# Gated branch sums at the end of a mixer stage: all on VectorE, in quarters, with one weight split moved between them

## The diff under test

VectorE now does all twelve sums of a layer, quarter by quarter; GpSimd does none. `total(i, jj)` adds quarter jj of the i-th branch to the first one. The second branch is added after one weight split, before the third branch's merges; the third is added right behind each of its merges. Of the fourth branch two quarters are merged and added ahead of the lower part of the second `w_mix_out` unit, two behind it. `low(jj - 1)` stands between a quarter's merge and its sum. The filler products fall from 15 to 5.

```diff
--- before.py
+++ after.py
@@ -1032,7 +1032,7 @@
                                                    for k in range(2)])
                         ins.then_inc(s_pe, P("merge", m, jj, l))
                     P.mark("unit", u)
-                warm(15)
+                warm(5)
                 tok_out(hTv, "mixout", l, between=lambda: norm(L.mem, "mem", l), ready=("merged", l))
 
 
@@ -2437,10 +2437,16 @@
                 ve.wait_ge(s_pe, P["mix end", l])
 
 
-                unit()
+                def total(i, jj, *name):
+                    js = slice(2 * jj, 2 * jj + 2)
+                    tt(first[:, js, :], first[:, js, :], L.Gt[:, 8 * BRANCHES[i] + 2 * jj:8 * BRANCHES[i] + 2 * jj + 2, :], ADD, *name)
+
+                unit()
+                for jj in range(4):
+                    total(1, jj)
                 for jj in range(4):
                     merge(BRANCHES[2], jj)
-                unit()
+                    total(2, jj)
                 unit()
 
                 def low(jj):
@@ -2448,14 +2454,18 @@
                     ve.wait_ge(s_act, A["merged", jj, l])
                     stt(hTv[1][:, js, :], first[:, js, :], 0.5, hTv[0][:, js, :].bitcast(F32), MUL, SUB, "merged", jj, l, after=False)
 
-                for jj in range(4):
-                    js = slice(2 * jj, 2 * jj + 2)
-                    merge(BRANCHES[3], jj)
-                    ve.wait_ge(s_pool, G["sum", BRANCHES[2], jj, l])
-                    tt(first[:, js, :], first[:, js, :], L.Gt[:, 8 * BRANCHES[3] + 2 * jj:8 * BRANCHES[3] + 2 * jj + 2, :], ADD,
-                       "sum", jj, l)
-                    if jj:
-                        low(jj - 1)
+                merge(BRANCHES[3], 0)
+                total(3, 0, "sum", 0, l)
+                merge(BRANCHES[3], 1)
+                low(0)
+                total(3, 1, "sum", 1, l)
+                unit()
+                low(1)
+                merge(BRANCHES[3], 2)
+                total(3, 2, "sum", 2, l)
+                merge(BRANCHES[3], 3)
+                low(2)
+                total(3, 3, "sum", 3, l)
                 low(3)
                 unit()
                 unit()
@@ -2885,14 +2895,6 @@
                 gp.wait_ge(s_act, A["oT2", l])
                 gp.wait_ge(s_dve, V["mix end", l])
                 gp.dma_start(L.mem, mem_in.rearrange("b (t p) d -> p (b t) d", t=2)).then_inc(s_mem, 16)
-                first = L.Gt[:, 8 * BRANCHES[0]:8 * BRANCHES[0] + 8, :]
-                for m in BRANCHES[1:3]:
-                    for jj in range(4):
-                        js = slice(2 * jj, 2 * jj + 2)
-                        gp.wait_ge(s_dve, V["merge", m, jj, l])
-                        gp.wait_ge(s_pool, G.n)
-                        gp.tensor_tensor(first[:, js, :], first[:, js, :], L.Gt[:, 8 * m + 2 * jj:8 * m + 2 * jj + 2, :],
-                                         ADD).then_inc(s_pool, G("sum", m, jj, l))
                 gp.wait_ge(s_dve, V["mem", l, "xn", 1, 1])
                 gain(f"xa{l}")
                 post(L.gb, 7 * l)
```

## What the kernel has to compute

```python
for l in range(DEPTH):                      # DEPTH = 2
    ...
    gates = jax.nn.sigmoid(z_gate).reshape(B, S, N_BRANCHES, D_MODEL)
    branches = (o_nsa, o_ret, o_rwkv, o_conv)
    merged = gates[:, :, 0] * (branches[0] @ w_branch[l, 0])
    for m in range(1, N_BRANCHES):
        merged = merged + gates[:, :, m] * (branches[m] @ w_branch[l, m])
    x = x + rms_norm(merged @ w_mix_out[l], ln_mix_post[l])
    h = rms_norm(x, ln_xa_pre[l])
    mn = rms_norm(mem, ln_mem[l])
    x = x + rms_norm(cross_attention(h, mn, xa_wq[l], xa_wkv[l], xa_wo[l]), ln_xa_post[l])
    ...
```

## The kernel as it stood

| what | before |
|---|---|
| time, median of 3 runs | 1896.88 us |
| profiled execution, its own time | 1893.93 us |
| its span | 1892.0 us |
| busy share of PE, DVE, ACT, POOL | 95%, 54%, 42%, 4% |
| mean granted TensorE clock | 0.994 |
| granted clock, 303 to 327 us and 920 to 944 us | 1.00 |
| PE waiting for DVE `arena` L215 (transposes), in all | 6.5 us, 7 times, longest 1.1 us |
| GpSimd's eight sums, layer one and two (start, length) | 293.74, 18.05 us; 910.99, 18.06 us |
| DVE's second wait for GpSimd, layer one | 0.57 us |
| next start of the transposes of `mem`, layer one and two | 323.05 us; 940.32 us |

### One profiled run, no edit

The page is one execution under the profiler, slowest core; times in us unless marked ns, Lnnn a source line. Parts: engine busy times, 40 slices in busy tenths (PEclk is TensorE's granted clock), DMA queues, the critical chain, the costliest instruction groups (busy, mean ns, idle before and its releaser), DMA issues.

```text
span 1892.0 us, 26308 instructions
## 1 busy us (share of the span) xinstructions
PE 1805.5 (95%) x11168; PEld 1416.6 (75%) x11168; DVE 1020.0 (54%) x1293; ACT 795.9 (42%) x1157; POOL 72.9 (4%) x90
## 2 busy tenths in 40 slices
PE   7998999999999999899999999999889999999987
PEld 6998998887888899899888788888764444444432
DVE  4776638746666677663874665675662222221112
ACT  4653345555444565333555544454632222222211
POOL 0000014000000000001400000000000000000000
PEclk9999999999999999999999999999999999999999
DMA  8444365534555434336553455442458999999997
GB/s 304 155 155 140 112 253 209 201 133 156 199 179 182 179 132 171 134 118 232 214 213 138 166 194 189 178 167 112 156 219 352 421 422 421 421 422 421 421 421 303
DMA packets 64507, 440.58 MB, mean 233 GB/s; under 512 B 7372, under 2 KB 7372, under 8 KB 14720
## 3 DMA queue, kind: packets, MB, share of 16 engines
q1 hardware_dynamic: 55440, 400.15, 54.9%
q0 software_dynamic: 8096, 35.30, 5.0%
q10 hardware_dynamic: 848, 3.38, 0.4%
HBM read 428.58 MB, written 10.23 MB: 232 GB/s over the span
## 4 chain that ended last, share of the span: by engine, by line
PE 73%; DMA 13%; DVE 8%; ACT 3%; POOL 2%; issue 1%; DVEq 0%; ACTq 0%; POOLq 0%
PE psum L191 71%; DMA hl_raw<-W 5%; DMA arena<-W 3%; DVE arena L205 2%; PE psum L195 2%; DVE hl L205 2%; DMA resid<-W 2%; DMA ring<-W 2%; DVE arena L215 2%; POOL arena L205 1%; DMA ht_raw<-W 1%; ACT arena L201 1%; ACT hl L201 1%; ACT L201 1%; DMA cst<-CS 1%
## 5 line engine op out<-in xcount | busy, mean ns | idle before, releaser
L191 PE MATMUL psum<-ht,hl 128*128 128x256 f32 (+1 forms) x4352 | 616.3, 302 | 7.1 <-DVE ht L205 6.6
L191 PEld LDWEIGHTS psum<-ht,hl 128*128 128x128 f32 x4352 | 570.7, 191 | 46.8 <-DVE ht L205 8.0
L205 DVE TENSOR_TENSOR hl<-ring,hl 128x2048 fp32r<-128x2048 f32 (+1 forms) x188 | 428.4, 2286 | 253.8 <-ACT hl L201 253.3
L201 ACT ACTIVATE hl<-ring 128x2048 fp32r<-128x2048 f32 (+1 forms) x188 | 353.6, 1885 | 108.2 <-PE psum L191 88.4
L201 ACT ACTIVATE arena<-psum 128x256 f32<-128x256 f32 (+5 forms) x278 | 128.9, 466 | 373.4 <-PE psum L191 339.8
L191 PE MATMUL psum<-hl,ax 128*128 128x512 f32 x1056 | 246.8, 393 | 7.2 <-DVE ax L205 7.2
L191 PEld LDWEIGHTS psum<-hl,ax 128*128 128x128 f32 x1056 | 198.5, 189 | 49.8 <-DVE ax L205 6.6
L191 PE MATMUL psum<-arena 128*128 128x128 f32 (+8 forms) x1520 | 167.7, 289 | 12.3 <-DVE arena L205 12.1
L191 PEld LDWEIGHTS psum<-arena 128*128 128x128 f32 (+3 forms) x1520 | 152.7, 177 | 24.0 <-DVE arena L205 13.1
L205 DVE TENSOR_TENSOR hx_raw<-hx_raw,psum 64x512 f32<-64x512 f32 x32 | 22.1, 691 | 193.0 <-ACT hx_raw L201 193.0
L191 PE MATMUL psum<-hl,ht 128*128 128x512 f32 (+2 forms) x624 | 124.0, 358 | 1.1 <-DVE ht L215 1.1
(11 more groups left out here) (116 smaller groups left out, 1603.7 us busy)
## 6 DMA issues: line engine op xcount, KB each, us to landing
ring<-W SPq DMA_DIRECT2D x233, 1024.0 KB, 4.9
hl_raw<-W SPq DMA_DIRECT2D x66, 1024.0 KB, 26.1
arena<-W SPq DMA_DIRECT2D x44, 1024.0 KB, 26.4
ht_raw<-W SPq DMA_DIRECT2D x24, 1024.0 KB, 26.2
resid<-W SPq DMA_DIRECT2D x11, 1024.0 KB, 27.2
gate_d<-arena POOLq DMA_DIRECT2D x32, 256.0 KB, 3.7
arena<-gate_d POOLq DMA_DIRECT2D x8, 1024.0 KB, 8.6
gn<-GB POOLq DMA_DIRECT2D x10, 512.0 KB, 4.3
```

Of the source, the lines that this page charges most:

```text
L191: return Nothing() if self.e is None else self.e.matmul(o, a, b, start=start, stop=stop, skip_group_check=skip_group_check)
L201: return self.e.activation(o, a, f, bias=bias, scale=scale)
L205: return Nothing() if self.e is None else self.e.tensor_tensor(o, a, b, op)
```

## A guess before measuring

VectorE's time up to ScalarE's last copy was taken to set the end: 4.5 us back against 5.5 and about 1.1 us added, net 2.1 us later per layer, 4.2 us for both, giving 1901 us, range 1893 to 1909.

## Timing with the edit

Run time stayed within half a per cent, up by 0.22%.

The changed kernel takes 1900.32 us (median of 14 runs) against 1896.55 us for the kernel before (14 runs): ratio 1.0022, 95% interval 1.0012 to 1.0032. It is slower by 3.8 us, beyond the noise and within half a per cent. Executions in a slower state (one of 2259 us, one of 4605 us) are left out of every time and ratio here.

A forecast was written before the change was run, and what follows sets the result against it.

The forecast's parts named there:

- the clock: TensorE before the first products: stands some 3.5 us with ten fillers fewer; a drop from 1.00 would cost a few microseconds more.
- VectorE's time up to the last copy sets the end: Mixer-output stage: normalisation of mem follows ScalarE's last merged-sum copy, so VectorE's time until then, not the products' start, decides.
- 4.5 us come back per layer: VectorE without GpSimd's sums: lower parts return 1.53 and 1.25 us, waits 0.56 and 0.57, last-stretch stretching an estimated 0.6.
- 5.5 us and 1.1 us are added: VectorE per layer: eight sums of 0.69 us, 5.5 us; lower halves ahead of the last sum with unfilled copy waits, about 1.1.
- The first products start 1.5 us earlier, but this ends in a longer stand: TensorE's mixer-output products: start about 1.5 us earlier, one wait of some 0.9 us inside, then longer standing before the transposes.
- The other side: VectorE's sums and halves pack more tightly, passing on the products' earlier start: both layers gain 1.5 us, 1894 us.

## Review

### Why the prediction was right, and where its sum was off

The forecast was 1901 us, range 1893 to 1909, most likely within half a per cent. The kernel takes 1900.32 us, 3.8 us more than before. The direction and the size were right; one term of the sum was mis-sized, and the clock was left out of it.

**The main cause.** The loss begins on VectorE, whose chain to ScalarE's last copy of the merged sum became 1.48 us longer per layer (20.94 to 22.42 us from the stage's first weight split), so that TensorE's transposes of `mem` come 1.47 us later (29.62 to 31.09 us). About 1.0 us of it is order: two lower halves (`low`, the lower part of a quarter of the merged sum, written by VectorE) were put ahead of sums that the copies wait for. Put behind the sums, with all else as changed, the copy came at 21.42 us and the kernel took 1896.79 us, ratio 0.9997 to the kernel before (0.9985 to 1.0009). About 0.5 us is the move of the sums itself: on VectorE they delay the copy by 5.24 us, on GpSimd they had delayed it by 4.71 us. Over two layers the chain gives 3.0 us; the rest of the 3.8 us is put down to TensorE's clock below, and how much of it that is in the median is not shown.

**"VectorE's time up to the last copy sets the end": right.** This was the step the forecast stood on: the end of the stage follows ScalarE's last copy, not the start of TensorE's products. With the eight sums left out of the changed kernel it took 1890.19 us, and the transposes came 5.2 us earlier per layer. With the ten filler products put back it took 1900.45 us and nothing came earlier, although the products then ran at full pace.

**"4.5 us come back per layer" once GpSimd no longer adds: too low.** VectorE in the kernel before, first layer, the merges of the third branch and then the last stretch:

```profile
297.13 2.47 DVE L215 SCALAR_TENSOR_TENSOR arena<-arena,psum 128x512 f32<-128x512 f32 x4
...
305.19 0.68 DVE L215 SCALAR_TENSOR_TENSOR arena<-arena,psum 128x512 f32<-128x512 f32 x1
...
308.89 1.76 DVE L215 SCALAR_TENSOR_TENSOR ht<-arena,ht 128x512 fp32r<-128x512 f32 x1
...
311.35 0.99 DVE L205 TENSOR_TENSOR arena<-arena 128x512 f32<-128x512 f32 x1
...
313.65 0.69 DVE L205 TENSOR_TENSOR arena<-arena 128x512 f32<-128x512 f32 x1
```

The lower parts of the weights gave back 1.38 and 1.27 us from start to start, close to the 1.53 and 1.25 us forecast. The term mis-sized is the last stretch, four merges, four sums and two lower halves: 9.15 us before (305.19 to the end of the sum at 313.65), 6.74 us after with the moved half and the split in between taken off. So 2.41 us came back where 1.73 us (two waits of 0.56 and 0.57 us and an estimated 0.6 us of stretching) had been counted. The waits were as forecast; the stretching was 1.28 us and not 0.6 us. Two operations show it: a lower half of 1.76 us (0.69 us after) and a sum of 0.99 us (0.69 us after).

**"5.5 us and 1.1 us are added", by the eight sums and by lower halves ahead of the last sum: nearly right.** The sums lengthened VectorE's chain by 5.70 us and the moved lower half with its wait by 0.83 us. The net was 1.5 us, not 2.1 us per layer.

**"The first products start 1.5 us earlier, but this ends in a longer stand": right.** They started 1.8 us earlier (17.36 to 15.55 us), and the hole before the transposes grew from 1.13 to 2.80 us. The wait inside the products that was put at 0.9 us was 0.43 us in layer two and none that the trace shows in layer one.

**The clock: named as a risk, but left out of the sum.** It fell twice in layer one of the trace and once in layer two. The fall in the first products of layer one was hidden behind VectorE. The fall behind the longer hole before the transposes was not: in layer one the second half of the mixer-output products took 12.20 us instead of 11.16 us. With 6 filler products in that hole, and VectorE's chain unchanged, they took 11.16 us again, the next normalisation came 1.3 us earlier (0.4 us in layer two), and the kernel took 1897.65 us. The interval of that ratio, 0.9996 to 1.0020, overlaps the changed kernel's, so the trace carries this more firmly than the times. So the longer chain costs twice, once as delay and once through the clock.

**Luck in the size.** The chain was counted at 4.2 us for both layers and came to 3.0 us; the clock, counted at nothing, added to it. The two errors made up for each other in part, and so the 4.2 us forecast ended close to the 3.8 us measured. In the two traces alone the clock's cost hardly shows, because in layer one the kernel before lost about as much in a 2.03 us wait of VectorE for the next gain rows; that wait is the longest of its kind in the nine traces of this case (0.19 to 1.08 us wherever else it shows), so it cannot be counted on for the medians.

**The other side did not come.** For 1894 us VectorE's operations would have had to pack so tightly that the early start of the products was passed on. The chain was 0.6 us per layer shorter than forecast, but still 1.48 us longer than before, and the copies, the next two splits and the normalisation stand behind its last sum.

**Why the sums were not free on GpSimd.** With GpSimd adding, the lower part of a weight unit, which has two inputs in SBUF, took 3.78 us instead of 2.29 us; merges, with one input in PSUM, kept their pace (2.47 us for four; without GpSimd three took 1.88 us, 0.60 us from start to start in both). With the stretching of the last stretch and the two waits for GpSimd's results this is what the sums cost there, and it is why taking them back cost only 0.5 us. The Trainium skill, page "SBUF — State Buffer", section "SBUF: two separate sides", has VectorE and GpSimd arbitrate for one pair of ports as an exclusive lock, taken for a whole instruction, where a VectorE operation has two inputs in SBUF and GpSimd reads SBUF too. These rows agree with it.

TensorE's granted clock stood at 1.00, or at 0.50 in a stretch behind a hole; a value between them is the mean of a stretch. The Trainium skill, page "TensorE: Matmul & The Clock Gate", section "What's actually happening", says that the clock is gated by how busy TensorE has been, with two levels, 1.2 and 2.4 GHz. The trace agrees on the two levels.

### What to carry to other kernels

When work moves between two engines that hold each other up, weigh what it takes from the critical engine in either place: here 5.24 us against 4.71 us, so the move alone was worth almost nothing, and leaving the sums out of either kernel showed it. On an engine that is full, order counts like work: an operation that nobody is waiting for, put ahead of one that a copy waits for, cost 1.0 us per layer. Starting TensorE earlier in front of a wait that stays only moves its idle time, and idle time ahead of full-rate products can cost the clock. Where the fillers stand counted here: ten of them ahead of the first products gained nothing (1900.45 us), six in the hole before the transposes and the second half gave some 2.7 us (1897.65 us).

### What the runs showed of the hardware that was not expected

- The same kernel, with the same chain on VectorE (30.11 and 30.12 us), kept TensorE's clock in one layer and lost it in the other: with a hole of 1.26 us before the transposes it stayed at 1.00, with 2.32 us it stood at 0.50 behind them, and the difference was 2.4 us. The layer whose first products were slow had the shorter hole and came out ahead. In the eighteen stages of the nine traces the clock fell behind all seven holes before the transposes of 2.32 us and more, and stayed at 1.00 in the other eleven, with holes of at most 1.27 us. The length of a hole alone does not settle it: behind 3.1 us ahead of the first products the changed kernel lost the clock in layer one and kept it in layer two, and behind 3.63 us it was the other way round in the kernel with the halves put back. What decides there stays open.
- GpSimd's eight adds, 18 us long, cost VectorE 4.7 us of delay, almost the 5.2 us by which it is delayed when it does them all itself.
- With 5 fillers in the kernel before, slow products (12.75 us instead of 11.13 us) delayed the transposes by 1.1 us through the weight ring: ScalarE's split waited 1.39 us for the ring place that TensorE gives back.
